# Scoring far dilated keys through absorbed weights: queries times key weights, then times x by token class

### What is the reference?

```python
def _dilated(q, k, v, slopes):          # k is hn @ w_in[dk], v is hn @ w_in[dv]
    ...
    for g, (w, d) in enumerate(DIL_PAIRS):   # (128, 1), (512, 4), (2048, 16): window, step
        hs = slice(g * DIL_HPG, (g + 1) * DIL_HPG)   # two heads a group
        groups.append((qh[:, hs], kh[:, hs], vh[:, hs], slopes[hs], w, d))
    def block(i):
        ...
        for qg, kg, vg, sg, w, d in groups:
            n_keys = w // d + 1
            dist = jnp.arange(n_keys) * d
            pos = t[:, None] - dist[None, :]
            ...
            s = jnp.einsum('bhqd,bhqjd->bhqj', qi, ki).astype(f32) - sg[None, :, None, None] * dist.astype(f32)
            p, lse = _softmax_masked(s, pos >= 0)
            outs.append(jnp.einsum('bhqj,bhqjd->bhqd', p.astype(dt), vi))
            lses.append(lse)
        alpha = jax.nn.softmax(jnp.stack(lses), axis=0)
        return jnp.concatenate([outs[g] * alpha[g][..., None].astype(dt) for g in range(len(outs))], axis=1)
...
for l in range(DEPTH):
    hn = _rmsnorm(h, g_pre_mix[l])
    proj = hn @ w_in[l]                      # splits into queries, keys, values of three head groups
    ...
    o_nsa = _nsa(...)
    o_dil = _dilated(dq, dk, dv, dil_slopes)
    o_hg = _hgrn2(hq, hf, hi, hg, lower_bounds[l])
    mix = jnp.concatenate([o_nsa, o_dil, o_hg], axis=-1) @ w_out[l]
    h = h + _rmsnorm(mix, g_post_mix[l])
    hn = _rmsnorm(h, g_pre_mlp[l])
    u = jnp.square(jax.nn.relu(hn @ w_up[l]))
    h = h + _rmsnorm(u @ w_down[l], g_post_mlp[l])
    gate = jax.nn.sigmoid(_rmsnorm(h, g_ple[l]) @ w_ple_gate[l])
    h = h + (p[l] @ w_ple_proj[l]) * gate
```

### What does the change do?

The two far groups no longer have keys. For each head, the 64 scaled queries are multiplied with the head's key weights (panel P_DK, now laid out with head channels on partitions), which gives 1024 numbers a query ("absorb", 2 groups by 8 tiles by 2 heads, float32: 64 stationary rows, 128 stationary columns, 64 moving). ScalarE and VectorE copy them from PSUM to AQ, ordered by token class (token modulo 4). The scores are AQ times x itself ("class_scores", 8 tiles by 2 groups by 4 classes, float32: 128 stationary rows, 32 stationary columns, 128 moving), with only the keys of a query's own class; the norm factors R are put in class order (RC) and multiplied after. GpSimd adds Xhi and Xlo into whole x in class order, one tile at a time, in a ring of XBUF = 4 tiles, in place of making the far masks. Scores of the far groups shrink from 2x512 to 2x128 columns; VectorE spreads the probabilities back to 2x512 with a class mask before they are turned. The near group's scores come from one matmul with a block-structured QD. P_DK is not split any more, VectorE's and ScalarE's splits of P_VA and P_D0 move earlier, and P_D0's first job moves ahead of the compressed second layer.

```diff
 NEAR = SEQ - NEAR0
-DW = 2 * SEQ + NEAR
+DW = 2 * P + NEAR
...
     half, tok = np.arange(P)[:, None] // OWN, O0 + np.arange(P)[:, None] % OWN
     s = np.arange(SEQ)[None, :]
     rel = tok - s
-    seen = (rel >= 0) & (s >= first)
-    t[:, TB_REL:TB_REL + SEQ] = np.where(seen, rel.astype(np.float32), -NEG)
-    t[:, TB_D0:TB_D0 + NEAR] = np.where(seen & (rel <= 128), dil[half] * rel.astype(np.float32), -NEG)[:, NEAR0:]
+    t[:, TB_REL:TB_REL + SEQ] = np.where((rel >= 0) & (s >= first), rel.astype(np.float32), -NEG)
+    row = np.arange(P)[:, None]
+    cls, head, far = row // 32, row % 32 // 16, O0 + 4 * (row % 16) + row // 32
+    for g, w, step, key, o in ((1, 512, 4, 4 * np.arange(P)[None, :] + cls, 0), (2, 2048, 16, 4 * np.arange(P)[None, :] + cls, P),
+                               (0, 128, 1, s[:, NEAR0:], 2 * P)):
+        r = far - key
+        ok = (r >= 0) & (r <= w) & (r % step == 0) & (key >= first)
+        t[:, TB_D + o:TB_D + o + key.shape[1]] = np.where(ok, dil[2 * g + head] * r.astype(np.float32), -NEG)
...
-        DK = view(aA, 2 * SEQ).rearrange("p (g t) -> p g t", g=2)
-        DK0 = view(aA + 1024, NEAR)
-        DVT = view(aA + 2496 + DW, NEAR)
-        DV = view(aA + 1216, 1280).rearrange("p (n c) -> p n c", c=P)
-        SRD = view(aA + 2496, DW)
+        AQ = view(aA, PAN).rearrange("p (g k c) -> p g k c", g=2, c=P)
+        SRX = view(aA, 2 * SEQ)
+        DV = view(aA + PAN, 1280).rearrange("p (n c) -> p n c", c=P)
+        DVT, SRD = view(aA + PAN + 1280, NEAR), view(aA + PAN + 1472, DW)
+        DK0, RC = view(aB + 4608, NEAR), view(aB + 4608 + NEAR, P)
+        XS = [view(o, SEQ) for o in (aB + 4096, aB + 4928, aA + PAN, aA + PAN + SEQ)]
         PTD = view(aB + 4608, 1280).rearrange("p (n c) -> p n c", c=P)
 
...
-            pool.wait_ge(S["const_in"], 16)
-            pool.wait_ge(S["tab_in"], 16)
+            nc.gpsimd.memset(QD, 0.0).then_inc(S["z_done"], 1)
+
+            def whole_x(n):
+
+                if n >= XBUF:
+                    pool.wait_ge(S["class_mm"], n - XBUF + 1)
+                nc.gpsimd.tensor_tensor(XS[n % XBUF].rearrange("p (r j) -> p r j", r=4),
+                                        Xhi[:, n, :].bitcast(fp32).rearrange("p (j r) -> p r j", r=4),
+                                        Xlo[:, n, :].bitcast(fp32).rearrange("p (j r) -> p r j", r=4),
+                                        ALU.add).then_inc(S["whole_set"], 1)
+
+            pool.wait_ge(S["x_lo"], KT)
             pool.wait_ge(S["lev_mm"], 1)
             pool.wait_ge(S["kt_mm"], 2)
-            for n, (step, at) in enumerate(((4, K_M4), (16, K_M16))):
-                where = SRD[:, n * SEQ:(n + 1) * SEQ]
-                nc.gpsimd.tensor_scalar(where, tab[:, TB_REL:TB_REL + SEQ], consts[:, K_SD + n:K_SD + n + 1], None,
-                                        ALU.mult).then_inc(S["far_set"], 1)
-                pool.wait_ge(S["far_set"], 2 * n + 1)
-                nc.gpsimd.tensor_tensor(where.rearrange("p (c u) -> p c u", u=step), where.rearrange("p (c u) -> p c u", u=step),
-                                        consts[:, at:at + step].unsqueeze(1).broadcast_to([P, SEQ // step, step]),
-                                        ALU.add).then_inc(S["far_set"], 1)
+            for n in range(XBUF):
+                whole_x(n)
+            pool.wait_ge(S["r_done"], 1)
+            pool.wait_ge(S["whole_set"], XBUF)
+            for r in range(4):
+                rows = slice(32 * r, 32 * r + 32)
+                if r:
+                    pool.wait_ge(S["rc_set"], r)
+                nc.gpsimd.tensor_copy(RC[rows, :], R[rows, :].rearrange("p (j r) -> p r j", r=4)[:, r, :]).then_inc(S["rc_set"], 1)
+            pool.wait_ge(S["rc_set"], 4)
...
+            act.wait_ge(S["qt_done"], 2)
+            act.wait_ge(S["z_done"], 3)
+            nc.scalar.activation(QT[:, 3:5, :].rearrange("p n (r i) -> p n r i", r=4),
+                                 bank[2][:, 256:384].rearrange("p (n i r) -> p n r i", n=2, r=4), ACT.Copy)
+            for hh in range(2):
+                r = slice(hh * HD, (hh + 1) * HD)
+                ins = nc.scalar.activation(QD[r, :].rearrange("p (r h i) -> p h r i", r=4, h=2)[:, hh],
+                                           bank[2][r, 192:256].rearrange("p (i r) -> p r i", r=4), ACT.Copy)
+            ins.then_inc(S["qd_done"], 1)
...
+            def absorbed(g):
+                act.wait_ge(*((S["w_used"], P_DK + 1) if g else (S["a_mm"], 1)))
+                nc.scalar.activation(AQ[:, g].rearrange("p k (r h i) -> p h (k r) i", r=4, h=2)[:, 0],
+                                     bank[2 * g][:, :].rearrange("p (x i) -> p x i", i=16), ACT.Copy).then_inc(S["a_act"], 1)
+
+            absorbed(0)
             act.wait_ge(S["ch_mm"], 1)
             nc.scalar.activation(CHS.rearrange("p b j n -> p (b j n)"), bank[6][:, 0:8 * NC], ACT.Sigmoid).then_inc(S["ch_sig"], 1)
+            absorbed(1)
 
...
+            lo(P_VA)
             dve.wait_ge(S["hgo_ev"], 1)
             dve.wait_ge(S["rs_hg"], 1)
             V2.tensor_tensor(MIX[:, 0:2, :], OG.rearrange("p (j t) -> p j t", j=2), BO.rearrange("p (j t) -> p j t", j=2),
                              ALU.mult).then_inc(S["oh_done"], 1)
 
-            lo(P_D0)
+
+            def absorbed(g):
+                dve.wait_ge(*((S["w_used"], P_DK + 1) if g else (S["a_mm"], 1)))
+                V2.tensor_copy(AQ[:, g].rearrange("p k (r h i) -> p h (k r) i", r=4, h=2)[:, 1],
+                               bank[2 * g + 1][:, :].rearrange("p (x i) -> p x i", i=16)).then_inc(S["a_dve"], 1)
+
+            absorbed(0)
             dve.wait_ge(S["ch_sig"], 1)
...
             score(0)
             score(1)
-            scaled((S["half_done"], 4), DK[:, 0, :], bank[0][:, :], R)
+            absorbed(1)
             weigh(0)
             weigh(1)
             dve.wait_ge(S["c2_mm"], 1)
             dve.wait_ge(S["z_done"], 2)
             V2.tensor_copy(kcT[:, 0:NC], bank[6][:, 256:256 + NC])
             V2.tensor_copy(vcR[0:NC], bank[6][0:NC, 320:448].rearrange("p (k e) -> p k e", k=NKV)).then_inc(S["c2_ev"], 1)
-            scaled((S["w_used"], P_DK + 1), DK[:, 1, :], bank[1][:, :], R)
-            lo(P_VA)
             dve.wait_ge(S["cs_mm"], 1)
             pc3 = PC.rearrange("p (g n) -> p g n", n=NCP)
-            link(V2.tensor_tensor(PC, bank[7][:, 192:288], tab[:, TB_CMP:TB_CMP + 96], ALU.add))
+            link(V2.tensor_tensor(PC, bank[6][:, 0:96], tab[:, TB_CMP:TB_CMP + 96], ALU.add))
             link(V2.tensor_reduce(cstat[:, 0:3], pc3, AX.X, ALU.min))
             link(V2.tensor_scalar(cstat[:, 0:3], cstat[:, 0:3], 1e25, None, ALU.min))
             link(V2.tensor_tensor(pc3, pc3, cstat[:, 0:3].unsqueeze(2).broadcast_to([P, NG, NCP]), ALU.subtract))
             V2.tensor_tensor(pc3, pc3, slope.unsqueeze(2).broadcast_to([P, NG, NCP]), ALU.mult).then_inc(S["cs_arg"], 1)
-            scaled((S["half_done"], 5), DK0, bank[0][:, 0:NEAR], R[:, NEAR0:SEQ])
+            scaled((S["half_done"], 4), DK0, bank[0][:, 0:NEAR], R[:, NEAR0:SEQ])
             scaled((S["w_used"], P_D0 + 1), DVT, bank[1][:, 0:NEAR], R[:, NEAR0:SEQ])
             lo(P_VB)
 
             dve.wait_ge(S["s_mm"], 3)
-            dve.wait_ge(S["far_set"], 4)
-            for n, (b, a, w, o) in enumerate(((4, 0, SEQ, 0), (5, SEQ, SEQ, 0), (7, 2 * SEQ, NEAR, 288))):
-                link(V2.tensor_tensor_reduce(out=SRD[:, a:a + w], in0=SRD[:, a:a + w] if n < 2 else tab[:, TB_D0:TB_D0 + NEAR],
-                                             in1=bank[b][:, o:o + w],
+            dve.wait_ge(S["rc_set"], 4)
+            link(V2.tensor_tensor(SRD[:, 0:2 * P].rearrange("p (g j) -> p g j", g=2), bank[7][:, 0:2 * P].rearrange("p (g j) -> p g j", g=2),
+                                  RC.unsqueeze(1).broadcast_to([P, 2, P]), ALU.mult))
+            for n, (a, w, scored) in enumerate(((0, 2 * P, SRD[:, 0:2 * P]), (2 * P, NEAR, bank[7][:, 288:288 + NEAR]))):
+                link(V2.tensor_tensor_reduce(out=SRD[:, a:a + w], in0=tab[:, TB_D + a:TB_D + a + w], in1=scored,
                                              scale=1.0, scalar=3e38, op0=ALU.add, op1=ALU.min, accum_out=dmin[:, n:n + 1]))
             V2.tensor_reduce(mneg[:, 6:7], dmin, AX.X, ALU.min).then_inc(S["s_ev"], 1)
             dve.wait_ge(S["cs_exp"], 1)
...
-            V2.tensor_scalar(SRD, SRD, rden[:, 6:7], None, ALU.mult).then_inc(S["p_done"], 1)
+            link(V2.tensor_scalar(crd, of_class, rden[:, 6:7], None, ALU.mult))
+            V2.tensor_tensor(SRX.rearrange("p (j r) -> p j r", r=4), SRD[:, 0:2 * P].unsqueeze(2).broadcast_to([P, 2 * P, 4]),
+                             crd.unsqueeze(1).broadcast_to([P, 2 * P, 4]), ALU.mult)
+            V2.tensor_scalar(SRD[:, 2 * P:DW], SRD[:, 2 * P:DW], rden[:, 6:7], None, ALU.mult).then_inc(S["p_done"], 1)
...
 
-            ready(P_DK)
-            rows_job(P_DK, 0, bank[0][:, :]).then_inc(S["half_done"], 1)
+            def absorb(g):
+
```

(149 more changed lines are left out.)

7 lines of the change are left out of this document (3 added, 4 removed).

### What does the profiler show before the change?

How to read it: one execution, slowest core, us unless ns; L and a number is a source line. 1 busy time by engine, 2 the same in 40 slices (tenths; PEclk the granted TensorE clock), 3 DMA queues, 4 the chain that set the end, 5 groups by cost and what they waited for, 6 DMA issues and landing times.

```text
span 223.1 us, 3706 instructions; the slowest of 8 cores (218.4 to 223.1 us)
## 1 busy us (share of the span) xinstructions
PE 219.0 (98%) x1581; PEld 143.5 (64%) x1581; DVE 89.4 (40%) x185; ACT 80.7 (36%) x131; POOL 7.0 (3%) x14
## 2 busy tenths in 40 slices
PE   8999999999999999999999999999999999999994
PEld 8887769978877677896677867443333333333594
DVE  1499289995995243476545030220010010000233
ACT  5489489782320764314335333110011011000142
POOL 2000000000550000000000000000000000000000
PEclk9999999998889999999999999999889988999999
DMA  5999999999995799998999999999999999996001
GB/s 137 326 335 328 278 348 323 344 331 346 351 336 192 219 297 317 329 350 285 261 303 314 326 338 344 351 328 348 354 341 338 355 331 345 341 344 222 6 3 47
DMA packets 11392, 65.32 MB, mean 293 GB/s; under 512 B 1648, under 2 KB 2800, under 8 KB 3952
## 3 DMA queue, kind: packets, MB, share of 16 engines
q1 hardware_dynamic: 11232, 65.08, 88.2%
q10 hardware_dynamic: 144, 0.00, 0.0%
HBM read 64.82 MB, written 0.26 MB: 292 GB/s over the span
## 4 chain that ended last, share of the span: by engine, by line
PE 98%; DVE 0%; ACT 0%; issue 0%; POOL 0%; POOLq 0%
PE bank L1271 17%; PE bank L1374 14%; PE bank L927 12%; PE bank L929 11%; PE bank L928 11%; PE bank L995 5%; PE bank L959 4%; PE bank L1423 3%; PE bank L1084 3%; PE bank L978 3%; PE bank L1320 2%; PE bank L1132 1%; PE bank L1158 1%; PE bank L1148 1%; PE bank L972 1%; PE bank L1063 1%
## 5 line engine op out<-in xcount | busy, mean ns | idle before, releaser
L927 PE MATMUL bank<-WX 128*128 128x512 f32 (+2 forms) x128 | 47.6, 372 | 0.0
L929 PE MATMUL bank<-WX 128*128 128x512 f32 (+2 forms) x128 | 45.1, 352 | 0.0
L928 PE MATMUL bank<-WX 128*128 128x512 f32 (+2 forms) x128 | 45.0, 352 | 0.0
L1271 PE MATMUL bank<-arena 128*64 128x512 f32 x136 | 32.6, 630 | 0.0
L927 PEld LDWEIGHTS bank<-WX 128*128 128x128 f32 x128 | 24.5, 191 | 5.8 <-issue 2.5
L929 PEld LDWEIGHTS bank<-WX 128*128 128x128 f32 x128 | 24.5, 191 | 3.4
L928 PEld LDWEIGHTS bank<-WX 128*128 128x128 f32 x128 | 24.6, 192 | 2.8 <-issue 0.2
L1271 PEld LDWEIGHTS bank<-arena 128*64 128x64 f32 x136 | 9.7, 143 | 18.8 <-issue 18.5
L883 DVE TENSOR_TENSOR arena<-bank,arena 128x256 f32<-128x256 f32 x2 | 0.9, 426 | 42.7 <-ACT arena L591 42.7
L1374 PE MATMUL bank<-late,arena 128*64 128x512 f32 x64 | 16.5, 664 | 0.0
L1374 PE MATMUL bank<-arena 128*64 128x512 f32 x64 | 15.4, 628 | 0.0
(11 more groups left out here) (223 smaller groups left out, 278.7 us busy)
## 6 DMA issues: line engine op xcount, KB each, us to landing
arena<-wst SPq DMA_DIRECT2D x42, 1024.0 KB, 17.6
late<-wst SPq DMA_DIRECT2D x14, 1024.0 KB, 13.0
arena<-twos_in SPq DMA_DIRECT2D x2, 1024.0 KB, 12.8
arena<-ones_in SPq DMA_DIRECT2D x3, 512.0 KB, 7.6
arena<-first SPq DMA_DIRECT2D x2, 256.0 KB, 3.0
arena<-gpost SPq DMA_DIRECT2D x2, 256.0 KB, 7.1
arena<-ctab SPq DMA_DIRECT2D x1, 400.0 KB, 19.1
arena<-xo SPq DMA_DIRECT2D x1, 256.0 KB, 11.6
```

What stands on the lines that cost most here:

```text
L927: mm(dst, a[0], b[0], start=start, stop=False)
L928: mm(dst, a[0], b[1], start=False, stop=False)
L929: return mm(dst, a[1], b[0], start=False, stop=stop)
L1271: ins = mm(dst[half * OWN:(half + 1) * OWN, :], x, cols_of(n, o, o + 512), start=start, stop=stop)
```

### How long did it take before?

| | |
|---|---|
| time, median of 3 runs | 225.44 us (225.36 to 225.6) |
| profiled execution's own time | 224.88 us |
| its span (slowest core, core 3) | 223.1 us |
| span of the other cores | 218.4 to 223.0 us |
| TensorE busy | 219.0 us (98%) |
| VectorE, ScalarE, GpSimd busy | 89.4, 80.7, 7.0 us |
| chain that ended last | PE 98% |
| DMA | 65.32 MB, mean 293 GB/s; 6, 3 and 47 GB/s in the last three fortieths of the span |
| GpSimd's part in 60 to 70 us | 4.32 us busy, 3 instructions |

### Did it help?

New time over old: 1.0038, so close to no change.

The changed kernel took 226.81 us (median of 20 runs), the kernel before 225.62 us (20 runs beside them). Nine of the 20 executions of the changed kernel count as slow, most of them at 228.2 to 229.6 us and one at 254.22, where the kernel before had none over 226.0; what sets them apart was not traced, and the ratio leaves them out. It is 1.0038, with a 95% interval of 1.0019 to 1.0056: slower by 0.4%, some 0.9 us, where a saving of 0.6 us was forecast. The profiled execution of the changed kernel has a span of 224.6 us on its slowest core, core 6; the other cores are at 221.2 to 224.3 us.

What follows compares the result with a forecast made beforehand. TensorE, busy for 98% of the span, was taken to bound the kernel. Removing 12.1 us and adding 12.7 us, or 11.5 us with some absorption overlap, saves about 0.6 us: 224.8 us, between 221.5 and 228.5.

Steps and rivals of the forecast that it cites:

- TensorE bounds the stretch: Whole kernel: TensorE is busy for 98% of the span, without gaps at the change, so time follows its summed work.
- DMA leaves room for a saving to reach the end: DMA runs far ahead of TensorE by the end, so a few microseconds saved mid-span should reach the end.
- key projection: Removed from TensorE: the 48 matmuls of P_DK, one every 0.227 us, 10.9 us.
- far scores: Removed from TensorE: the two far score pairs, from 102.7 to about 103.8 us, some 1.2 us.
- absorption: Added on TensorE: 64 records at 0.1 us each, 6.4 us, less if the two row halves overlap.
- Class scores: Added on TensorE: 128 records of 32 stationary columns, 4.4 to 7.3 us if column quarters overlap, taken as 5.3.
- Switches: Added on TensorE: going into and out of six small matmul groups may cost 1 us.
- GpSimd takes 1.4 us a tile: GpSimd rebuilding x: about 1.4 us a tile, four tiles ready, others hidden behind D0 and value tiles; under 1 us waiting.
- The strongest way to the other side: Rival: 32-column matmuls overlap at most two at a time, GpSimd sums exceed 2 us, TensorE waits; 228 us; slower overall 0.35.

### Why was the prediction wrong?

The forecast was a saving of 0.6 us, from 12.1 us of matmuls removed and 11.5 us added; the measured change is a loss of about 0.9 us (ratio 1.0038, 1.0019 to 1.0056). The main cause is a wait of 2.4 us on TensorE that the forecast did not have, and a fall of its clock behind that wait. With two scalings on VectorE and two copies on ScalarE moved to an earlier place, and nothing else changed, the kernel took 215.12 us against 218.79 us before on the same chip (0.9831); that is another chip than the one of the 1.0038.

- *TensorE bounds the stretch, and DMA leaves room for a saving to reach the end.* Right: the reordered kernel ends 3.7 us sooner, and DMA has not taken it back.
- *Removed: 10.9 us of key projection and 1.2 us of far scores.* This held: 12.1 us less the 8.3 us that the additions took makes 3.8 us, and the reordered kernel gained 3.7 us (3.3 us by the usual span of a core).
- *Added: absorption 6.4 us, of which 5.2 was taken.* Too high: 64 records took 3.9 us, 0.061 each. The rate came from matmuls of 128 stationary columns over all 128 rows (0.1 us a record); on 64 rows, with one head in each half, they ran closer together. The forecast allowed for "a little" overlap and took 1.2 us off.
- *Class scores 5.3 us, between 4.4 and 7.3.* Near enough, a little high: 4.4 us for 128 records of 32 columns. The lower bound came from 0.034 us a record, measured where the granted clock was 0.81 (54.8 to 56.7 us); at a clock of 1.00 the class scores took 0.032 each, so that it met the bound is in part luck.
- *Switches 1 us.* No such cost is left over in the reordered kernel's balance.
- *GpSimd takes 1.4 us a tile, and costs under 1 us of waiting.* This step failed, in size and in kind. The size came from an addition with plain rows; a tile, read at a stride of four, took 2.2 us. But TensorE waited for no tile. It waits for VectorE, two of whose 128x96 operations took 2.10 and 2.04 us in place of 0.26 while GpSimd was reading SBUF; a scaling that TensorE needed stood behind them. With GpSimd's last four tiles left out these operations took 0.26 us again and the kernel 215.29 us (0.9845). The Trainium skill, SBUF — State Buffer, section "SBUF: two separate sides", has the rule: GpSimd and VectorE share a port pair that one instruction holds to its end, and a VectorE operation with two SBUF inputs is blocked by a GpSimd one that reads SBUF. By that rule the trace agrees line by line: the second operation ended at 99.88 us, 0.12 us after GpSimd's last tile (99.76), and the neighbours with an input in PSUM or with one input kept 0.26, 0.25 and 0.17 us.
- *The strongest way to the other side: column quarters that do not overlap, and TensorE waiting for tiles 4 to 7, 228 us.* The quarters overlapped well (0.032 us a record). GpSimd's sums did take over 2 us, as this rival said, but TensorE waited for none of them; the loss came from GpSimd by another way, through VectorE.
- *The clock was not in the forecast.* Behind the 2.4 us wait it was 0.50 (1.2 GHz) for some 3.4 us on five of eight cores, where the kernel before had 1.00 on all. With the wait filled by ten matmuls of no use that end when it ends, no core fell, and the eight needed 117.3 to 117.6 us from the wait to the end; with the wait empty, the six cores that can be read fell and needed 118.7 to 118.8 us. A wait of 1.9 us put into the kernel before made five cores fall in one execution, and these ended 1.1 to 2.3 us later than the three that did not. The slowest core sets the time, so the worst case of the eight is what is paid. The Trainium skill, TensorE: Matmul & The Clock Gate, section "What's actually happening", names two states, 1.2 GHz for an engine that has been idle and 2.4 GHz for a busy one. The trace agrees with the levels, 0.50 behind the wait and 1.00 ahead of it; three of the eight cores kept 1.00 behind the same wait, and on two cores of a later run it was 0.81 for long stretches, a third level.

The balance, by the usual span of a core: 216.3 us before, 213.0 with the order changed, 215.6 with the wait filled. The changed kernel itself was run on a third chip, where the kernel before was at 216.1: cores that kept their clock ended at 214.9 to 215.0 us, cores that fell at 216.1 to 217.7. That is a gain of 3.3 us, a wait that costs about 2 to 2.5 us, and 1.3 to 1.7 us by the clock (1.7 within one execution, 216.6 and 216.7 against 214.9 and 215.0): the wait alone would have left a gain of about 1 us, and the fall made a loss of it. One execution in which no core was held back took 219.26 us there, against 218.67 before (1.0027). On the chip of the 1.0038 neither the order nor the wait was varied, so that the same sum holds there is inferred from the same 2.42 us wait and the same fall in its profile.

What stays open is why some cores fell and others with the same wait did not. GpSimd's writes alone did not hold up VectorE: where the kernel before was given its wait, seven fills by GpSimd of 0.21 us each ran beside a VectorE operation on 128x2048 with both inputs in SBUF, which took 2.29 us, as it does elsewhere in the kernel before (mean 2.286), and the fills kept their 0.21 us too. Earlier, at 63 to 72 us, the same holding up stretched eight additions of VectorE with both inputs in SBUF from 5.15 to 8.73 us, mainly two of them, of 2.4 us each; TensorE did not wait for them. The kernel before had it too: one of the eight took 1.45 us, the others about 0.6, while GpSimd's addition of 1.47 us ran beside it. So a sign of it was in the trace before the change was made.

### What carries over to other kernels?

When work goes to GpSimd, and GpSimd reads SBUF, list the VectorE operations that run beside it and have both inputs in SBUF, and ask what stands behind them in VectorE's order. Here each such operation waited for the GpSimd instruction in progress, up to its whole length of 2.1 us, though it is itself one of 0.26 us. Move what TensorE needs ahead of them. On a kernel in which TensorE never idles, price a wait of two microseconds at its length plus what the clock may lose behind it on the slowest core, here 1.3 to 1.6 us.

### What did the runs show that was not expected?

- A wait of 1.9 us was enough to halve the granted clock on five of eight cores, and on two, two and three in other executions; in the profiled one these cores ended up to 2.3 us later than the others.
- Float32 matmuls with 64 stationary rows and 128 columns, alternating between the two row halves and two banks, ran at 0.061 us a record of 64 moving columns at a granted clock of 1.00; with 32 stationary columns in four column quarters, at 0.032 us a record of 128 (32 records in 1.01 us).
- GpSimd's addition of two 128x512 inputs read at a stride of four took 2.2 us, against 1.4 us for the addition of the kernel before. The two differ in the second input as well (there a row of constants repeated along the tile), so how much the stride alone costs was not measured.
